# A decoder block on eight cores: a new order of work planned with later landing loads, half-wise second norm, last store in two halves

### Which function is being tuned?

```python
# x (8, 2048, 1024) f32, c (8, 1024); w_in (1024, 3072), w_ff1 (1024, 4096), w_ff2 (4096, 1024)
mod = silu(c) @ w_ada + b_ada                       # six vectors of 1024 per sequence
shift1, scale1, gate1, shift2, scale2, gate2 = split(mod)
h = rms_norm(x, norm1_g) * (1 + scale1) + shift1
b_gate, c_gate, u, q, k, v = split(h @ w_in)        # six parts of 512
y_conv = b_gate * causal_conv3(c_gate * u, conv_w)
q, k = rms_norm per head of 64 (8 heads)
y_attn = stick_breaking_attention(q, k, v)          # log-sigmoid scores, reverse cumulative sums, exp
x = x + gate1 * (concat(rms_norm(y_conv), rms_norm(y_attn)) @ w_out)
h2 = rms_norm(x, norm2_g) * (1 + scale2) + shift2
x = x + gate2 * (square(relu(h2 @ w_ff1)) @ w_ff2)
```

### Which lines change?

The scheduler's constants for loads change: 0.32 MB/us in place of 0.33 and a landing 2.2 us behind the transfer in place of 1.7 for loads issued in the first 60 us of its simulation, 0.25 MB/us and 4.0 us for later ones. The reciprocal roots of the second norm (`NR`) are taken for two blocks of rows at a time in place of four. The first half product of an F1 group (kc 0 to 3) waits only for columns 0 to 3 of the transposed norm, the second half for columns 4 to 7. The last store of 128 rows by 1024 columns is split in two of 512 columns, each issued when its F2 result is there. No product or sum changes. All of the planned order behind the first differing decision can come out otherwise, since the scheduler is greedy.

```diff
-DMA_RATE = 0.33
+DMA_RATE = 0.32
+DMA_LATER = 0.25
...
-                op("P", x, ("M", ("w1", s if s < 4 else -1, qq)), *[("A" if on_act(("N", t, kc)) else "D", ("N", t, kc)) for kc in range(8)], ("D", ("A", 11)), ("P", f1[f1.index(x[:-1]) - 1] + (1,)) if f1.index(x[:-1]) else None)
+                op("P", x, ("M", ("w1", s if s < 4 else -1, qq)), *[("A" if on_act(("N", t, kc)) else "D", ("N", t, kc)) for kc in range(4)], ("D", ("A", 11)), ("P", f1[f1.index(x[:-1]) - 1] + (1,)) if f1.index(x[:-1]) else None)
             else:
                 g = x[:-1]
                 n = f1.index(g)
+                t = FSTEPS[s][1]
+                ops[("P", x)] += [("A" if on_act(("N", t, kc)) else "D", ("N", t, kc)) for kc in range(4, 8)]
...
-        op("A", ("NR", t), *[("A" if t else "D", ("NS", t, b)) for b in range(4)])
+        for p in range(2):
+            op("A", ("NR", t, p), *[("A" if t else "D", ("NS", t, b)) for b in (2 * p, 2 * p + 1)])
         for b in range(4):
-            op("D", ("NN", t, b), ("A", ("NR", t)), ("P", ("N", t - 1, 7)) if t else None, ("M", ("out", 0)) if t else None)
+            op("D", ("NN", t, b), ("A", ("NR", t, b // 2)), ("P", ("N", t - 1, 7)) if t else None, ("M", ("out", 0)) if t else None)
...
-            links = max(links, t + (0 if e == "S" else 1.0)) + mb / DMA_RATE
-            done(("M", name), links + 1.7)
+            links = max(links, t + (0 if e == "S" else 1.0)) + mb / (DMA_RATE if t < 60 else DMA_LATER)
+            done(("M", name), links + (2.2 if t < 60 else 4.0))
...
+                if (t, tbi) == (3, 3):
+                    break
                 sp.wait_ge(v_ev, VEV[("F2", 12 + t, tbi, 1)])
                 sp.dma_start(out=out_d[t * 512 + tbi * 128:t * 512 + (tbi + 1) * 128, :], in_=x1[t][tbi]).then_inc(st_out, 16)
+        for fh in range(2):
+            sp.wait_ge(v_ev, VEV[("F2", 15, 3, fh)])
+            sp.dma_start(out=out_d[S - 128:S, fh * 512:fh * 512 + 512], in_=x1[3][3][:, fh * 512:fh * 512 + 512]).then_inc(st_out, 16)
...
-                    pe.wait_ge(v_ev, max(VEV[("N", t, kc)] for kc in range(8) if not on_act(("N", t, kc))))
-                    if t:
-                        pe.wait_ge(a_ev, max(AEV[("N", t, kc)] for kc in range(0, 8, 2)))
+                pe.wait_ge(v_ev, max(VEV[("N", t, kc)] for kc in range(4 * h, 4 * h + 4) if not on_act(("N", t, kc))))
+                if t:
+                    pe.wait_ge(a_ev, max(AEV[("N", t, kc)] for kc in range(4 * h, 4 * h + 4, 2)))
                 pe.wait_ge(ld_ring[base + h], 16 * loads)
```

More of the change, by code:

```diff
@@ L801, in _ @@
             for tbi in range(4):
+                if (t, tbi) == (3, 3):
+                    break
                 sp.wait_ge(v_ev, VEV[("F2", 12 + t, tbi, 1)])
                 sp.dma_start(out=out_d[t * 512 + tbi * 128:t * 512 + (tbi + 1) * 128, :], in_=x1[t][tbi]).then_inc(st_out, 16)
+        for fh in range(2):
+            sp.wait_ge(v_ev, VEV[("F2", 15, 3, fh)])
+            sp.dma_start(out=out_d[S - 128:S, fh * 512:fh * 512 + 512], in_=x1[3][3][:, fh * 512:fh * 512 + 512]).then_inc(st_out, 16)
         sp.wait_ge(st_out0, 16 * 4)
-        sp.wait_ge(st_out, 16 * 12)
+        sp.wait_ge(st_out, 16 * 13)
     @block.gpsimd
@@ L1145, in part @@
             if k == "NR":
-                t = task[1]
-                e = AEV[task]
+                t, p = task[1:]
+                e, col = AEV[task], 4 * t + 2 * p
                 if t:
-                    act.wait_ge(a_ev, max(AEV[("NS", t, b)] for b in range(4)))
+                    act.wait_ge(a_ev, max(AEV[("NS", t, b)] for b in (2 * p, 2 * p + 1)))
                 else:
-                    act.wait_ge(v_ev, max(VEV[("NS", t, b)] for b in range(4)))
-                act.activation(out=sm(SM_SS2 + 4 * t, 4), in_=sm(SM_SS2 + 4 * t, 4), func=AF.Ln, bias=sm(SM_EPS)).then_inc(a_ev, 1)
+                    act.wait_ge(v_ev, max(VEV[("NS", t, b)] for b in (2 * p, 2 * p + 1)))
+                act.activation(out=sm(SM_SS2 + col, 2), in_=sm(SM_SS2 + col, 2), func=AF.Ln, bias=sm(SM_EPS)).then_inc(a_ev, 1)
                 act.wait_ge(a_ev, e - 1)
-                act.activation(out=sm(SM_RS2 + 4 * t, 4), in_=sm(SM_SS2 + 4 * t, 4), func=AF.Exp, scale=-0.5).then_inc(a_ev, 1)
+                act.activation(out=sm(SM_RS2 + col, 2), in_=sm(SM_SS2 + col, 2), func=AF.Exp, scale=-0.5).then_inc(a_ev, 1)
             if k == "N":
@@ L1320, in part @@
                 t, tbi = task[1:]
-                dve.wait_ge(a_ev, AEV[("NR", t)])
+                dve.wait_ge(a_ev, AEV[("NR", t, tbi // 2)])
                 if t:
```

### What does the profiler show before the change?

The page is one execution under the profiler, slowest core; times in us unless marked ns, Lnnn a source line. Parts: engine busy times, 40 slices in busy tenths (PEclk is TensorE's granted clock), DMA queues, the critical chain, the costliest instruction groups (busy, mean ns, idle before and its releaser), DMA issues.

```text
span 1021.5 us, 18225 instructions; the slowest of 8 cores (1004.6 to 1021.5 us)
## 1 busy us (share of the span) xinstructions
PE 946.4 (93%) x5152; PEld 414.9 (41%) x5152; DVE 691.8 (68%) x1045; ACT 558.2 (55%) x755; POOL 39.7 (4%) x55
## 2 busy tenths in 40 slices
PE   1489899999899999889999997999999999999998
PEld 1234334344344334333434343444444444444443
DVE  1168769667466999957778785987646666655557
ACT  3188878999699887968888840342231111111110
POOL 5000000000000000000000000010000000000000
PEclk9599999999899999989999998999999999999999
DMA  9999204100702680074444466127043140400013
GB/s 180 157 199 178 80 2 66 19 1 9 137 2 42 152 191 10 9 117 83 84 83 83 84 157 217 40 34 133 1 76 63 28 83 5 79 1 2 21 75 152
DMA packets 42108, 80.05 MB, mean 78 GB/s; under 512 B 1696, under 2 KB 20256, under 8 KB 42016
## 3 DMA queue, kind: packets, MB, share of 16 engines
q0 software_dynamic: 34096, 50.33, 30.5%
q1 hardware_dynamic: 7920, 28.56, 8.1%
HBM read 118.73 MB, written 8.39 MB: 124 GB/s over the span
## 4 chain that ended last, share of the span: by engine, by line
PE 84%; DMA 8%; DVE 3%; issue 2%; ACT 1%; POOL 0%; DVEq 0%; another core or an unknown queue 0%; ACTq 0%; POOLq 0%
PE ps L1026 22%; PE ps L1014 20%; PE ps L949 8%; PE ps L1043 5%; PE ps L919 5%; DMA arena<-w_ada 5%; PE ps L1037 5%; PE ps L993 4%; PE ps L1074 4%; PE ps L1057 4%; DMA arena<-w_ff 3%; PE ps L936 3%; PE ps L1078 1%; PE ps L979 1%; DVE arena L1374 1%
## 5 line engine op out<-in xcount | busy, mean ns | idle before, releaser
L1026 PE MATMUL ps<-arena 128*128 128x512 bf16 x1024 | 231.5, 382 | 7.8 <-DMA arena<-w_ff 6.1
L1014 PE MATMUL ps<-arena 128*128 128x512 bf16 x1024 | 230.2, 381 | 3.0 <-DMA arena<-w_ff 3.0
L1374 DVE TENSOR_TENSOR arena<-arena 128x1024 bf16<-128x1024 f32 (+3 forms) x160 | 169.7, 1061 | 60.6 <-ACT arena L1194 56.9
L1167 ACT ACTIVATE arena<-ps 128x512 f32<-128x512 f32 x96 | 57.4, 598 | 242.3 <-PE ps L1014 238.4
L1179 ACT ACTIVATE arena<-ps 128x1024 f32<-128x1024 f32 (+3 forms) x160 | 142.7, 892 | 29.9 <-PE ps L1078 17.6
L1194 ACT ACTIVATE arena<-ps 128x1024 f32<-128x1024 f32 (+3 forms) x160 | 141.7, 885 | 30.2 <-PE ps L1043 28.2
L1187 ACT ACTIVATE arena<-arena 128x1024 bf16<-128x1024 f32 (+3 forms) x160 | 148.3, 927 | 11.0 <-ACT arena L1179 0.7
L1347 DVE TENSOR_TENSOR arena<-arena 128x512 bf16<-128x512 f32 x128 | 88.6, 692 | 96.9 <-ACT arena L1167 93.2
L1026 PEld LDWEIGHTS ps<-arena 128*128 128x128 bf16 x1024 | 98.9, 98 | 130.7 <-issue 17.4
L1014 PEld LDWEIGHTS ps<-arena 128*128 128x128 bf16 x1024 | 98.7, 98 | 121.4 <-issue 7.9
L1354 DVE TENSOR_TENSOR arena<-ps,arena 128x512 f32<-128x512 f32 x128 | 88.5, 691 | 46.6 <-PE ps L1026 45.3
(11 more groups left out here) (90 smaller groups left out, 667.7 us busy)
## 6 DMA issues: line engine op xcount, KB each, us to landing
arena<-w_ff POOLq DMA_DIRECT2D x28, 1024.0 KB, 12.8
arena<-w_ada POOLq DMA_DIRECT2D x12, 1024.0 KB, 15.2
arena<-x SPq DMA_DIRECT2D x16, 512.0 KB, 9.0
out<-arena SPq DMA_DIRECT2D x16, 512.0 KB, 2.6
arena<-x SPq DMA_DIRECT2D x3, 2048.0 KB, 17.3
arena<-w_in POOLq DMA_DIRECT2D x5, 1024.0 KB, 62.0
arena<-w_out SPq DMA_DIRECT2D x8, 512.0 KB, 4.3
arena<-x POOLq DMA_DIRECT2D x4, 512.0 KB, 53.8
```

The source lines that it names most:

```text
L1014: last = pe.matmul(bank(BANK[g]), lhsT=ring[base + h][:, kc % 4, ffc * 128:(ffc + 1) * 128], rhs=h2T[t][:, kc, :], start=kc == 0, stop=kc ...
L1026: last = pe.matmul(bank(BANK[g]), lhsT=gT[s % 2][:, ffc, tbi * 128:(tbi + 1) * 128], rhs=ring[base + 2 + h][:, ffc % 4, fh * 512:(fh + 1) ...
L1374: dve.tensor_tensor(out=a_v[n % NA][:, :, qlo:512], in0=u_v[n % 4][:, :, qlo:512], in1=r_v[n % 2][:, :, qlo:512], op=ALU.mult).then_inc(v_ ...
```

### How long did it take before?

| what | value |
| --- | --- |
| median of 3 runs (lowest, highest) | 1024.09 us (1022.34, 1025.14) |
| profiled execution, its own time | 1023.13 us |
| span of the slowest core (5) | 1021.5 us |
| spans of cores 0 to 7 | 1006.4, 1017.6, 1021.5, 1009.0, 1010.3, 1021.5, 1004.6, 1020.9 us |
| granted TensorE clock of cores 0 to 7 | 0.998, 0.991, 0.978, 0.996, 0.983, 0.978, 0.996, 0.990 |
| TensorE busy | 946.4 us (93%) |
| VectorE busy | 691.8 us (68%) |
| ScalarE busy | 558.2 us (55%) |
| largest groups | FFN's second product, L1026, 231.5 us; its first, L1014, 230.2 us |

### Did it help?

Faster: a run takes 1.2% less time than it did.

The changed kernel takes 1011.44 us, the kernel before on the same chip 1023.87 us: ratio 0.9879 (95% interval 0.9862 to 0.9897), 12.4 us less. The forecast was 1014 us, 1005 to 1025 us.

A forecast was written before the change was run, and what follows sets the result against it. The prediction took TensorE, busy 93% of the span, to bound the kernel. Last stop 7, early stops 4, store 0.5 and norm waits 0.5, less 2 for attention order, gave 10 us saved: 1014 us, range 1005 to 1025 us.

The forecast's parts named there:

- TensorE's stops bound the kernel: Whole kernel: TensorE, busy 93% of the span, sets the end; only its stops and low clock behind them can pay.
- the chain of waits is TensorE's own work nearly throughout: Whole kernel: the waits that lead to the end were read as TensorE's own work nearly throughout.
- The load stops of the first 60 us: Head of the kernel: these stops are for loads at the full rate of the queue and stay.
- The two early stops: Ahead of 590 us: waits of 5.1 us for modulation and 3.0 us for FFN weights; about 4 us back.
- The last stop: Around 613 us: 6.1 us wait for second-product weights plus 2.7 us low clock; output projection fills it, about 7 us back.
- The finer norm waits: Waits on the norm: they lie on few stops, counted as 0.5 us saved.
- the store: Kernel end: last store hangs 3.0 us behind the last VectorE instruction; half the bytes should save 0.5 us.
- A shuffled attention order: Attention: the order is shuffled and may fit worse, set against the gains as 2 us lost.
- The sum: Whole kernel: 7 + 4 + 0.5 + 0.5 - 2 = 10 us saved; faster was given 0.72.

### Why was the prediction right, and where it was wrong?

The main cause of the 12.4 us is that TensorE no longer stands still for loads that land later than the fixed order assumed, on the cores where they land latest. Two such stops, 5.1 us for modulation weights and 3.0 us for FFN weights on core 5, are gone, and 6.7 us of full clock came back around them (mean granted clock 0.89 to 1.00 over 30 us and 0.83 to 1.00 over 20 us). A third went from 6.1 to 4.8 us, and the 60 products behind it from 15.8 to 14.8 us. Core 5 went from 1021.5 to 1007.0 us; core 6, whose stops had been short, from 1004.6 to 1002.7. Two cores make a pair in which one comes late, now the one and now the other (by 12 us at the median over 52 executions of the kernel before), and the time is that of a late core. With the scheduler's load constants alone, which take away the two early stops, the kernel took 1017.6 us, half of the gain.

- **TensorE's stops bound the kernel.** Right. The busy times of TensorE, VectorE and ScalarE moved by less than 1%, and the time fell by 1.2%. That the chain of waits is TensorE's own work nearly throughout was a generous reading: it is 84% of it, and loads are 8%. The load stops of the first 60 us stayed as forecast (12.9 us on core 5, 12.5 after).
- **The two early stops: 4 us back of 8.1.** Under-sized. All 8.1 us of waiting went, and the 6.7 us of clock around them came back, of which 0.7 us had fallen while TensorE stood; the prediction had counted clock only for the last stop. A fall of the clock follows from TensorE standing still: with 20 spare products put into the first stop, 2.4 us of it were left on core 5 and the mean clock of 50 us was 0.97 in place of 0.93. The Trainium skill says so under "TensorE: Matmul & The Clock Gate", HAM oscillation: a wait for a DMA makes the clock fall to its lower level, and the work behind it starts there. These traces agree for the long stops: around each of the three on core 5 part of the time was at 1.2 GHz (mean granted clock 0.89, 0.83 and 0.66 of the windows around them), and from 630 us on, 7 us behind the last one, it was all at 2.4 GHz. They also show two limits. Not every stop has it: on core 1 before the change one of 3.9 us for the same last load left the clock at 1.00 from 605 to 640 us. And a load isn't needed: half of the 3.4 us around the second stop lay ahead of it, behind short waits for ScalarE and VectorE, and with the load constants alone all eight cores had a mean clock of 0.89 from 420 to 435 us behind a wait of 1.9 us for ScalarE.
- **The last stop: 7 us back of 8.8, filled by the output projection.** The price was right (60 products behind the stop took 15.76 us, and 13.11 us on a core at the full clock, so 2.7 us beside the 6.1 of waiting), but what comes back of it was not: this step failed. The projection did move there, 32 products in place of 12, but the weights took 25.7 us to land where they took 24.3, and only 1.3 us of waiting and 1.0 us of slow work came back; over the eight cores the stop's mean was 3.9 us and is 3.7. The step took the landing as given. It depends on what else the core loads: with the load constants alone and the residual loads of two tiles held until the weights had landed, these landed within 18.2 us, the stop was gone on every core and the kernel took 1007.4 us, against 1017.6 us without the hold (on another chip; by ratio to the kernel before on the same chip 0.9808 against 0.9939). The Trainium skill states, under "DMA: Bandwidth & Descriptors", Issuing engines are not separate DMA queues, that loads issued from different engines run on the same 16 DMA engines and interleave; by that, residual loads issued from SyncE slow weight loads issued from GpSimd. The traces agree: with the load constants alone the weights took 27.0 us beside those loads, and at most 18.2 us without. They don't show that it is the core's own residual loads alone: all eight cores held theirs back, and the neighbour's may have part in it.
- **The finer norm waits and the store: 0.5 us each, added.** The store was right: 3.0 us from the last VectorE instruction to the end became 2.4. As a sum the rest was wrong. With the halved roots, half waits and halved store alone the kernel was 4.9 us slower (ratio 1.0048), and on top of the load constants they were worth 6.2 us (1017.6 to 1011.4 us). They let the FFN's first product begin sooner (434.0 us in place of 436.9 on core 5). With the old constants it then met the same late load, and stopped for 7.0 in place of 3.0 us; with that load issued early by another order of tasks, the same parts cost nothing, 6.6 us less. The half waits themselves are worth about 1 us, within the noise (1012.4 us without them).
- **A shuffled attention order: 2 us lost.** About right in size. Outside the three load stops, TensorE's idle time from 60 to 720 us on core 5 went from 19.0 to 21.6 us (window less busy time, less the load stops). That the order of the attention is the reason is likely and not shown.
- **The sum.** 10 us forecast, 12.4 measured, partly by luck, as errors cancel: 10.1 us too little on the early stops (8.1 of waiting and 6.0 of slow work are 14.1 against 4), 4.7 too much on the last (2.3 against 7). With 0.6 for the store and 2.6 lost elsewhere these make 14.4 us for core 5, which gained 14.5; the slowest core's span fell from 1021.5 us (core 5) to 1009.4 us (core 3), 12.1 us, so the metric took only part.

Why the parts don't add: the early stops, taken away one at a time, were largely given back. With the one modulation task moved by hand behind three attention units, its stop and low clock went, yet the kernel took only 0.15% less: VectorE then waited 2.8 us for output weights on core 5, and the last stop grew from 3.9 to 5.2 us in the mean of the eight cores. With the convolution tasks ahead of the output projection, the stop at the FFN's first product went and the last grew to 7.3 us in the mean; with both edits the kernel saved 4.6 us and the last stop was 8.1 us in the mean. A later landing in the plan acts on all loads at once.

Left open: why the roots and the store, by the order they bring, are worth 5 us on top of the constants. Two things go with it. The low clock from 420 to 435 us that all cores have with the constants alone (0.89, some 1.7 us) isn't there. And the last stop is 3.7 in place of 7.0 us in the mean of the eight cores: the last of the weights that share a buffer are issued 1.9 us ahead of the residual loads of the last two tiles, on core 5 (587.8 against 589.7 us), where with the constants alone they come together. That fits the held loads, but neither was tried by itself. Open too is what makes one core of a pair late.

### What carries over to other kernels?

In a kernel whose order is fixed ahead, a long stop of TensorE for a load (5.1 and 6.1 us here) cost some 2.7 us more in slow work behind it, and taking one stop away made a later one longer where its load was not issued earlier too. Ask for each stop which other loads of the same core are under way beside the late one, and hold back those that aren't needed yet: here that took one version from 0.9939 to 0.9808 of the time of the kernel before. Read all cores, since the time is the slowest core's: a core's own stops tell what holds it up, and a stop's mean over all cores tells whether it really went.

### What was not expected of the hardware?

- With the two residual loads held back, and every large stop behind 600 us gone, the eight cores ended within 1.3 us of each other (1004.5 to 1005.8 us).
- 4 MB more of residual loads under way on every core beside 4 MB of weights (f32 in HBM) stretched the weights' landing from at most 18.2 to 27.0 us on core 5, and the TensorE stop that followed had a mean clock of 0.72 in its 10 us.
- The clock also fell without a load: 0.89 from 420 to 435 us on all eight cores with the load constants alone, behind a wait of 1.9 us for ScalarE.
